# Second tile's pre-norm and eight head chunks placed beside the first tile's body in slot 0 of a hybrid decoder trunk

**Trace summary.** The page is one execution under the profiler, slowest core; times in us unless marked ns, Lnnn a source line. Parts: engine busy times, 40 slices in busy tenths (PEclk is TensorE's granted clock), DMA queues, the critical chain, the costliest instruction groups (busy, mean ns, idle before and its releaser), DMA issues.

```text
span 3944.5 us, 62599 instructions; the slowest of 8 cores (3919.8 to 3944.5 us)
## 1 busy us (share of the span) xinstructions
PE 3367.9 (85%) x18248; PEld 1507.1 (38%) x18248; DVE 2212.9 (56%) x4316; ACT 2162.5 (55%) x3565; POOL 884.1 (22%) x1699
## 2 busy tenths in 40 slices
PE   5589878899788897798978979888898989898988
PEld 2234433344333443333433433333333334343333
DVE  2665563664655745647546464646556564747453
ACT  3655555555556554665545555655565656565531
POOL 1122112221122211222212222222222222222211
PEclk8599989999899998999989999999999999999989
DMA  7278658886578784575777878787787778786876
GB/s 134 31 111 126 89 79 112 127 121 97 78 103 125 114 120 72 92 114 93 119 133 111 133 136 134 108 131 113 121 125 124 117 115 131 113 136 99 137 119 129
DMA packets 285685, 445.72 MB, mean 113 GB/s; under 512 B 87600, under 2 KB 90160, under 8 KB 285232
## 3 DMA queue, kind: packets, MB, share of 16 engines
q0 software_dynamic: 231840, 405.04, 69.4%
q1 hardware_dynamic: 53520, 36.66, 4.1%
HBM read 836.16 MB, written 18.51 MB: 217 GB/s over the span
## 4 chain that ended last, share of the span: by engine, by line
PE 61%; DVE 15%; issue 10%; ACT 10%; DMA 3%; DVEq 1%; ACTq 0%; SPq 0%; POOL 0%; POOLq 0%
PE P L802 32%; PE P L948 15%; PE P L937 5%; PE P L815 3%; DVE act L1168 2%; ACT sq L990 2%; PE P L871 1%; DVE x L1179 1%; DVE arena L1245 1%; ACT L1133 1%; DVE arena L1210 1%; DVE H L1373 1%; DMA x<-xT_in 1%; PE P L854 1%; PE P L873 1%
## 5 line engine op out<-in xcount | busy, mean ns | idle before, releaser
L802 PE MATMUL P<-act,wsl 128*128 128x512 bf16 (+1 forms) x10240 | 2031.3, 355 | 132.1 <-DVE act L1168 43.5
L802 PEld LDWEIGHTS P<-act,wsl 128*128 128x128 bf16 x10240 | 882.2, 101 | 1182.4 <-issue 345.8
L948 PE MATMUL P<-H,wsl 128*128 128x512 bf16 (+1 forms) x3520 | 668.6, 344 | 15.8 <-DVE H L1373 15.6
L1365 DVE SCALAR_TENSOR_TENSOR tmpf<-tmpf,P 128x512 f32<-128x512 f32 (+1 forms) x440 | 261.5, 594 | 414.2 <-ACT tmpf L1133 414.1
L1133 ACT ACTIVATE tmpf<-P 128x512 f32<-128x512 f32 (+1 forms) x440 | 228.5, 525 | 468.1 <-PE P L802 453.1
L815 PE MATMUL P<-sq,ones 128*128 128x512 bf16 (+1 forms) x720 | 235.7, 357 | 229.4 <-ACT sq L990 223.0
L948 PEld LDWEIGHTS P<-H,wsl 128*128 128x128 bf16 x3520 | 292.5, 98 | 340.7 <-issue 40.1
L1424 POOL DMA_DIRECT2D wsl<-w_in_u x336 | 178.1, 533 | 729.1 <-PE P L937 370.1
L1424 POOL DMA_DIRECT2D wsl<-w_gate_u x352 | 187.5, 533 | 572.0 <-PE P L802 412.6
L1315 DVE TENSOR_TENSOR arena<-P,arena 64x256 f32<-64x256 f32 (+1 forms) x272 | 109.7, 403 | 360.1 <-ACT arena L1102 358.2
L1373 DVE TENSOR_TENSOR H<-P,tmpf 128x512 bf16<-128x512 f32 (+1 forms) x440 | 263.6, 599 | 62.2 <-PE P L802 42.2
(11 more groups left out here) (147 smaller groups left out, 3507.1 us busy)
## 6 DMA issues: line engine op xcount, KB each, us to landing
wsl<-w_gate_u POOLq DMA_DIRECT2D x352, 256.0 KB, 5.0
wsl<-w_up_u POOLq DMA_DIRECT2D x352, 256.0 KB, 5.2
wsl<-w_down_u POOLq DMA_DIRECT2D x256, 352.0 KB, 7.8
wsl<-w_in_u POOLq DMA_DIRECT2D x336, 256.0 KB, 5.2
wsl<-w_out_u POOLq DMA_DIRECT2D x128, 256.0 KB, 4.9
yT<-F SPq DMA_DIRECT2D x32, 256.0 KB, 6.0
x<-xT_in SPq DMA_DIRECT2D x24, 256.0 KB, 13.0
rope_sb<-rope SPq DMA_DIRECT2D x12, 512.0 KB, 9.2
```

The source lines that it names most:

```text
L802: ins = mm(P[bank.bank][:, 0:n], lhsT=w[:, kc, :], rhs=act[:, kc, XC(s)], start=(kc == 0), stop=(kc == 7))
L948: ins = mm(P[s.bank.bank][:, 0:n], lhsT=w[:, kc, :], rhs=H[:, kc, s.lo:s.hi], start=(kc == 0), stop=(kc == 10))
L1365: stt(tf, tf, 1.0, P[s.bank.bank][:, 0:n], ALU.add, ALU.mult).then_inc(S["sg"].h, S["sg"].tick(s.tb))
```

**Starting point.**

| | before |
|---|---|
| runs | 3953.84, 3958.72, 4410.15 us; median 3958.72 |
| profiled execution | 3945.5 us, span 3944.5 us (core 5, the slowest; cores 3919.8 to 3944.5) |
| granted TensorE clock | 0.936 to 0.940 over the eight cores |
| PE / DVE / ACT / POOL busy | 85% / 56% / 55% / 22% of the span |
| PE busy in tenths, first six of 40 slices | 5 5 8 9 8 7 |
| chain that ended last | PE 61%, DVE 15%, issue 10%, ACT 10%, DMA 3% |

**Task.**

```python
for l in range(DEPTH):                       # 4
    hn = rms_norm(x, pre_mix_norm[l])
    z = hn @ w_in[l]                         # 1024 x 1792
    q, k, v, xb, gate = jnp.split(z, splits, axis=-1)
    o_att = swa_prompt(rope(q), rope(k), v, sinks[l])       # or swa_sample with the cache
    h_seq = rg_lru(xb, ...)                  # conv of width 4, gates, scan over time
    o_lru = h_seq * jax.nn.gelu(gate, approximate=True)
    merged = concat(rms_norm(o_att, ...), rms_norm(o_lru, ...))
    x = x + rms_norm(merged @ w_out[l], post_mix_norm[l])
    hf = rms_norm(x, pre_ffn_norm[l])
    f = (silu(hf @ w_gate[l]) * (hf @ w_up[l])) @ w_down[l] # 1024 x 2816 x 1024
    x = x + rms_norm(f, post_ffn_norm[l])
```

**Patch.** Tile 1's first norm (`pre`) and its head (eight chunks, without `pad`) leave the output projection of slot 0 and the beginning of slot 1; they form one list that is merged with slot 0's body, where an FFN stands in the other slots. In slot 1 only `pad` and the first q and k chunks remain beside `lag`. In every slot `pad` (a small GpSimd copy) now comes ahead of the head's chunks and not between `xb` and `gate`, so that each head step stands one place later against `lag`. In the residual (`post1`, `post2`) the addition of the chunk before is put ahead of the multiplication where the temporary buffer is the one that this addition frees; which otherwise is the order as it was.

```diff
     def head_list(self, t, l):
         out = [(0.1, lambda: self.add("layer_in", t=t, l=l))]
+        pad = [(0.1, lambda: self.add("pad", t=t, l=l))]
         for c in range(4):
             def xb(c=c):
...
             out.append((0.1, xb))
-        out.append((0.1, lambda: self.add("pad", t=t, l=l)))
         for c in range(4):
             def gate(c=c):
...
             out.append((0.1, gate))
-        return out
+        return out, pad
...
-                self.merge(self.head_list(t, l) + qk[:3], lag)
+                head, pad = self.head_list(t, l)
+                self.merge(pad + ([] if i == 1 else head) + qk[:3], lag)
...
             if f is not None:
                 ff, sts = self.ffn_list(*f)
             else:
-                ff, sts = [], []
+                ff, sts = self.pre_list("pre", 1, 0, 6) + self.head_list(1, 0)[0], []
             self.merge(body, ff)
...
-            elif i == 0:
-                tail = self.pre_list("pre", 1, 0, 6)
             self.merge(out, tail)
...
-                        if s.ta >= 2:
-                            name, key = plan.ta_end[s.ta - 2]
+                        to = F1 if what == "post2" and l == DEPTH - 1 else x
+                        cols = FC(s) if what == "post2" and l == DEPTH - 1 else XC(s)
+
+                        def add(cc, ta):
+                            q.wait_ge(S["ta"], S["ta"].at(s.nn, cc))
+                            tt(to[:, cc, cols], x[:, cc, XC(s)], tmpa[ta % 2][:, 0:n], ALU.add).then_inc(S["res"].h, S["res"].tick(s.nn, cc))
+
+                        name, key = plan.ta_end[s.ta - 2] if s.ta >= 2 else ("", ())
+                        early = c > 0 and (name, key) == ("res", (s.nn, c - 1))
+                        if early:
+                            add(c - 1, s.k)
+                        if name:
                             q.wait_ge(S[name], S[name].at(*key))
                         stt(tmpa[s.ta % 2][:, 0:n], F1[:, c, FC(s)], ...).then_inc(S["ta"].h, S["ta"].tick(s.nn, c))
-                        to = F1 if what == "post2" and l == DEPTH - 1 else x
-                        cols = FC(s) if what == "post2" and l == DEPTH - 1 else XC(s)
-                        for cc, ta in ([(c - 1, s.k)] if c > 0 else []) + ([(c, s.ta)] if c == 7 else []):
-                            q.wait_ge(S["ta"], S["ta"].at(s.nn, cc))
-                            tt(to[:, cc, cols], x[:, cc, XC(s)], tmpa[ta % 2][:, 0:n], ALU.add).then_inc(S["res"].h, S["res"].tick(s.nn, cc))
+                        if c > 0 and not early:
+                            add(c - 1, s.k)
+                        if c == 7:
+                            add(c, s.ta)
```

**Outcome.** Slower: a run takes 1.5% more time than it did.

| | before | after |
|---|---|---|
| median of four runs | 3968.22 us (3953.84 to 4410.15) | 4085.1 us (4010.94 to 4330.83) |
| ratio | | 1.0153, 95% interval 1.0095 to 1.0211 |
| spans of the eight cores, profiled execution | 3920 to 3944 us | 3938 to 4010 us |
| slowest core / its PE, DVE, ACT busy | core 5, 3944.5 us / 85%, 56%, 55% | core 3, 4009.9 us / 86%, 55%, 54% |

The kernel became slower; 3959 us (3944 to 3974) had been forecast. The ratio leaves out the runs in which a whole die ran long at a lower clock (4330.83 and 4139.34 us after, 4410.15 us before).

The account below looks back on a forecast made before the run. The body was taken as bound by short ScalarE and VectorE steps, lag mostly by VectorE's chain. Terms +9 +4 -4 -5 gave +4 us on runs near 3956, forecast as 3959 us, range 3944 to 3974.

Parts of the forecast that it names:

- nothing, within 3 us: Later slots: pad moved and head steps one place later were taken to change the time by nothing, within 3 us.
- the strongest way to a slower kernel: Start of every lag: the shifted order stalls TensorE; 2 us in each of 14 slots would give 3986 us.
- 9 us of delay: End of slot 0's body: head chunks behind the last attention values start the output projection about 9 us later.
- the chunks' own time: Slot 0's body: 64 head matmuls take 14 us at full clock, more at low clock; 5 us fill TensorE's waits.
- The norm in the body: Slot 0's body: the norm's eight VectorE steps and its ScalarE squares add about 4 us, having only partial room.
- The output projection was to give back 4 us: Slot 0's output projection: about 4 us back, from losing the norm's eight sum matmuls and starting at a higher clock.
- these 24 at 5.2 us: Output projection's start: 24 matmuls that took 6.44 us before would take near 5.2 us at full clock.
- Lag of slot 1 was to give back 5 us: Slot 1's lag: about 5 us back, losing the head's 3.94 us wait and ScalarE's evictions, minus a lower FFN clock.
- the lower clock at the FFN's start: After slot 1's lag: emptier TensorE lowers the clock at the FFN's start; subtracted within lag's 5 us, no separate size.
- +4 us forecast: Slots 0 and 1: sum of +9 delay, +4 norm, -4 output projection and -5 lag, called about no change.

**Why the prediction was wrong.**

The measured ratio of 1.0153 is some 60 us. About 15 us of it are the change's: that is what cores with an undisturbed clock lost (3933.8 us before, 3949.2 after). The rest goes with stretches at a granted clock of 0.8125, between the usual levels 0.5 and 1.0: in the profiled execution the cores 2 and 3, which spent 480 and 470 us at it, took 4007 and 4010 us, and the cores without it 3938 to 3954 us. That put the time outside the forecast range, and the prediction had no term for it. Of the 15 us two causes lie in the kernel, the order in the later slots and the work moved in slots 0 and 1.

1. The main cause in the kernel is the shifted order in the later slots: with `pad` ahead, each `xb` chunk of the head stands one place later against lag, the residual and norm at a slot's start. The prediction took that as nothing, within 3 us, and this step failed. It had named this mechanism as the strongest way to a slower kernel, at 2 us a slot. Measured: the traces with the shifted order are 9.2 us (plus or minus 2.7) longer over slots 2 to 15 than those without it. With the move in slots 0 and 1 alone, cores that kept the usual clock took 3938.3 us, with the whole change 3949.2, before 3933.8. Only the order differs between the first two, so 10.9 of 15.4 us go to it. How such a difference splits is uncertain by some us: with the norm alone moved, at an unchanged order, slots 2 to 15 of one execution were 7.6 us longer than before, half of it in one stage. Lag itself leaves no doubt: in slots 10 to 15 it took 35.7 to 36.0 us in the four kernels with the old order and 36.8 to 37.0 in the four executions with the new one. The whole loss lies there, 9.5 us over 14 lags; four of them (slots 2, 4, 6 and 8) lost nothing, the others 0.4 to 1.6 us. The trace shows how: the norm's first sum matmul stood behind three head chunks (24 matmuls) and its square was ready; behind two, TensorE waited 0.53 us for ScalarE, and at the start of the FFN 17 matmuls then took 5.36 us in place of 3.85, at a granted clock of 0.81 over the stretch in place of 1.00. That is no single case: in the lags of slots 10 to 15 the first sum waited 0.55 us with the new order and 0.00 with the old one, and TensorE had 2.7 us at the lower level (0.5, 1.2 GHz) in place of 1.3. At half speed 1.4 us more of it costs some 0.7 us (an estimate), and with the wait that is the 1.1 us by which such a lag grew. That the wait brings on the lower clock is the order in which things happen in the trace, and is argued; that the order costs is shown. `pad`'s own place in GpSimd's queue, moved alone, cost 0.1 us, and the reordered addition in the residual acts at one step of slot 1 only.

2. The head's eight chunks in the body: their place, behind the last attention values, was forecast rightly; 9 us of delay were forecast, and 11 came. The gap from these values to the output projection grew from 5.5 to 16.7 us. The term too small was the chunks' own time, put at 14 us, with 5 us of waits filled. The 64 matmuls took 16.2 us, as the first 16 of them still ran at the lower clock (5.51 us), and the waits of that gap before (0.22, 2.64 and 1.07 us) were filled, 3.9 us. Spreading the chunks over attention didn't help (output projection 11.9 us late), since behind a chunk TensorE still waited 3.01 us for VectorE. In that stage a chunk delays the next step of a chain TensorE, ScalarE, VectorE, and the waits come after it as before.

3. The norm in the body was put at 4 us. With the whole change the stretch from the last recurrence scan to the last attention values grew from 53.5 to 57.1 us; with the norm moved alone it grew by 2 us. Mechanism and size are right for the change as a whole; where the other 1.6 us come from stays open.

4. The output projection was to give back 4 us and gave 5.3 (23.3 to 18.0 us). It begins with TensorE at the high level: its first 40 matmuls after the narrow ones (24 of them wide) took 5.91 us, where 24 (16 wide) took 6.44 before. The prediction had put these 24 at 5.2 us at full clock, as if all were wide, so it took the higher clock as worth too little.

5. Lag of slot 1 was to give back 5 us, as the head and the wait of 3.94 us in front of its last norm would go, and it gave nothing: from the output projection's end to the next recurrence gates 46.3 us before, 46.9 after. This is the step that failed in slots 0 and 1. The wait wasn't the head's. It is VectorE waiting for the second q and k chunk, and it grew to 5.03 us: without the head TensorE was busy 17.4 of 30 us at a granted clock of 0.67 (27.5 of 34 us at 0.93 before), and the chunk's first result came 3.7 us after its start where it had come after 2.0. The FFN began at a low clock too (0.69 over 11 us, 1.00 before), and a table load of 1.28 us moved ahead of the residual. The prediction named the lower clock at the FFN's start, but not the one inside lag nor the table load.

Slots 0 and 1 together: +4 us forecast. From the last scan of slot 0 to slot 1's recurrence gates 10.1 and 11.1 us were measured in two profiled executions of the change; over the two slots whole they are 7.3 and 8.0 us, against an execution of before that was itself some 2 us late at that scan. Of the 6 us between 4 and 10, 5.6 us are lag's. With the order, +15.4 us on cores at the usual clock.

Whether the rest of the first measurement is the change's isn't settled. In that execution cores 4 and 5 had 140 us at a granted clock of 0.8125 beside the spells of cores 2 and 3. On another chip the same kernel had runs at 3955.7 to 3958.2 us beside 3940.6 to 3946.7 of before, a ratio of 1.0067 (1.0033 to 1.0101), and the kernel before had runs with such a reduced mean clock too. So the change doesn't need these stretches and before isn't free of them. Whether the change makes them more frequent stays open: on that chip some core with a mean granted clock between 0.80 and 0.93 was seen in 8 of 12 runs of the changed kernel, 10 of 29 of before, 3 of 11 with the move in slots 0 and 1 alone and 5 of 11 with the norm alone moved; on another chip in 6 of 7 runs of before. These are too few to tell. Without such stretches the time would probably have been inside the forecast range, but the step on the later slots would still have failed.

**What to carry to other kernels.**

Where engines walk one interleaved list, an edit that is meant for one slot is also to be looked at in all the others: here a small copy moved ahead shifted four chunks by one place in every slot, and some 1 us in each of ten lags came to as much as the stage that was meant (9.2 us beside 10.1). Count how many matmuls stand ahead of the first one that waits on another engine, before and after. And here work taken out of a stage with waits on other engines gave back nothing (46.3 and 46.9 us), and put into a chain of small steps it filled none of TensorE's waits: with the chunks spread over that stage they came to 28.0 us, before to 26.1.

**What the runs showed of the hardware.**

Beside the two levels 0.5 and 1.0 (1.2 and 2.4 GHz) the records hold stretches at a granted clock of 0.8125. Core 3 and core 0 of the same execution of the changed kernel, in the same stretches after their own starts:

```profile
791.00:837.00 46.00, 43.13 (x200) 18.28 (x199) 28.82 (x49) 23.68 (x37) 7.93 (x15) 0.81 0.65 92
1242.00:1291.00 49.00, 46.19 (x218) 18.37 (x216) 22.86 (x53) 26.42 (x46) 10.64 (x21) 0.81 0.77 113
```
```profile
791.00:837.00 46.00, 40.91 (x270) 19.89 (x269) 37.88 (x65) 27.48 (x41) 10.18 (x19) 1.00 0.68 98
1242.00:1291.00 49.00, 40.94 (x246) 18.83 (x244) 31.81 (x63) 29.29 (x64) 9.31 (x20) 0.98 0.88 138
```

Core 3 is at 0.81 where core 0 is at 1.00 and 0.98. It came and went in spells of 3 to 67 us, and in this execution it held cores 2 and 3 together, and 4 and 5 together, not their whole dies. The Trainium skill, "TensorE: Matmul & The Clock Gate", Part 1, section "Seeing it yourself", tells of a current limiter that takes a die to 13/16 of the clock once three of its cores run dense matmuls. The level agrees (13/16 is 0.8125); the extent doesn't in this execution, where cores 0 and 1 had none of it, and there the records decide.
